# A two-layer streaming encoder: the first tile's mixer and outputs alone, the second tile's beside 21 early gate/up units

## The edit

The first tile's mixer runs with no norms merged in, and the first tile's outputs follow it with nothing beside them. The two gain loads (post-mixer and pre-FFN) move behind the third mixer turn. The second tile's four norms, its whole mixer and the norms of the second half become one lane beside the gate/up slots of the first tile. There are 21 early units instead of 17; 9 are kept as before, so 12 are loaded again instead of 8. The later segment of gate/up slots has 46 slots instead of 54, and the second half's outputs still begin at slot 44 of it.

```diff
-EARLY = 17
+GAINS_AFTER = 2
+OTHER_AHEAD = 0
+OTHER_BESIDE = (0, 0, 0, 0, 0, 0, 0, 0)
+EARLY = 21
 KEPT = 9
...
+TILE_LINE = "xa0 cv0 th1 | ri1 | cg0 ex1 ix1 sq1 pp0 | hs0 | bg0 bx1 ge1 sc0 | ga1 yl1"
...
-        norms = self.blocks([("n", 0, 0, b) for b in range(4, NB)], ahead=3)
         self.room = range(NTMP, NTMPALL)
-        turns = self.even_units(0, [(j, t) for t in range(2) for j in range(4)], ALONE_LINE)
         setup = iter(range(SETUP_PARTS))
-        for i in range(4):
-            for k, piece in enumerate(turns.pop(0)):
+        for i, turn in enumerate(self.even_units(0, [(j, 0) for j in range(4)], ALONE_LINE)):
+            for piece in turn:
                 piece()
...
-                if NORM_EVERY[k]:
-                    next(norms, None)
-            if i == 1:
-                self.set_gain(POST_MIX, 0)
+            if i == GAINS_AFTER:
+                self.set_gain(POST_MIX, 0, ("pe", self.n["pe"]))
                 self.set_gain(PRE_FFN, 0)
+        self.banks_for_mixer_and_outputs()
+        other = self.blocks([("n", 0, 0, b) for b in range(4, NB)], lag=NORM_LAG)
+        for i in range(OTHER_AHEAD):
+            next(other)
+        for i, _ in enumerate(self.blocks([("o", 0, 0, b) for b in range(4)])):
+            if OTHER_BESIDE[i]:
+                next(other, None)
         self.room = range(NTMPALL - 10, NTMPALL)
-        for piece in turns.pop(0):
-            piece()
-        self.banks_for_mixer_and_outputs()
-        outs = self.blocks([("o", 0, 0, b) for b in range(4)])
-        pieces = [piece for turn in turns for piece in turn]
-        for _ in range(AHEAD_OF_OUTS):
-            pieces.pop(0)()
-        for _ in outs:
-            for _ in range(PER_OUT):
-                pieces.pop(0)()
+        pieces = [piece for turn in self.even_units(0, [(j, 1) for j in range(4)], TILE_LINE) for piece in turn]
         self.banks_for_mixing()
...
-        self.beside((0, 0), first, [(self.merge((self.run(pieces), len(pieces)), (norms, NB + 1 + NORM_LAG)), len(pieces) + NB + 1 + NORM_LAG,
-                                     0, n - LAST_SLOTS)], stop=n - LAST_SLOTS)
+        left = 5 + NORM_LAG - OTHER_AHEAD - sum(OTHER_BESIDE)
+        lane = itertools.chain(other, self.merge((self.run(pieces), len(pieces)), (norms, NB + 1 + NORM_LAG)))
+        self.beside((0, 0), first, [(lane, left + len(pieces) + NB + 1 + NORM_LAG, 0, n - LAST_SLOTS)], stop=n - LAST_SLOTS)
...
-    def set_gain(self, slot, l):
-        self.add("gain", slot=slot, l=l, after=self.gain_xn[slot])
+    def set_gain(self, slot, l, behind=None):
+        self.add("gain", slot=slot, l=l, after=behind or self.gain_xn[slot])
```

## The computation

```python
def even_mixer(h, ...):                      # layer 0
    z = h @ w_in
    xa, ga, bg, cg, hs = split(z, ...)       # 512 columns each
    xa = causal_dwconv(xa, conv_w) + conv_b
    ya = rg_lru(xa, ...) * gelu(ga)          # a recurrence over positions
    yb = bg * causal_dwconv(cg * hs, sc_conv_w)
    return concatenate([ya, yb]) @ w_out

def swiglu(h, w_gate, w_up, w_down):
    return (silu(h @ w_gate) * (h @ w_up)) @ w_down

for layer in range(2):
    m = mixer(rms_norm(h, norm_mix_pre))
    h = h + rms_norm(m, norm_mix_post)
    f = swiglu(rms_norm(h, norm_ffn_pre), ...)
    h = h + rms_norm(f, norm_ffn_post)
```

## Baseline

| | |
|---|---|
| time, median of 3 runs | 1368.29 us (1367.59 to 1368.3) |
| the profiled execution | 1367.81 us, span of its slowest core 1366.2 us |
| TensorE matmuls, busy | 1307.5 us (96%) |
| VectorE, busy | 596.8 us (44%) |
| ScalarE, busy | 502.1 us (37%) |
| GpSimd, busy | 226.0 us (17%) |
| read from and written to memory | 259.87 MB, 33.55 MB |

### One profiled run, no edit

How to read it: one execution, slowest core, us unless ns; L and a number is a source line. 1 busy time by engine, 2 the same in 40 slices (tenths; PEclk the granted TensorE clock), 3 DMA queues, 4 the chain that set the end, 5 groups by cost and what they waited for, 6 DMA issues and landing times.

```text
span 1366.2 us, 18825 instructions; the slowest of 8 cores (1360.7 to 1366.2 us)
## 1 busy us (share of the span) xinstructions
PE 1307.5 (96%) x6448; PEld 602.7 (44%) x6448; DVE 596.8 (44%) x841; ACT 502.1 (37%) x759; POOL 226.0 (17%) x500
## 2 busy tenths in 40 slices
PE   3887999999999999999999999999999999999997
PEld 1333444444444444444444444444444444444443
DVE  3787645666664344423364335423354222221122
ACT  3667774576763332221143233221143201111110
POOL 3213212011022121011022113011022102000000
PEclk9998999999999999999999999999999999999999
DMA  9999997777488539844568429944468439962022
GB/s 209 191 168 206 208 184 176 139 123 124 85 227 181 148 92 185 140 77 78 101 184 185 138 88 169 156 72 84 85 176 182 129 108 170 170 103 50 30 94 93
DMA packets 52077, 188.09 MB, mean 138 GB/s; under 512 B 6032, under 2 KB 6160, under 8 KB 51728
## 3 DMA queue, kind: packets, MB, share of 16 engines
q0 software_dynamic: 29520, 106.57, 47.9%
q1 hardware_dynamic: 22320, 80.26, 17.8%
q10 hardware_dynamic: 144, 0.05, 0.0%
HBM read 259.87 MB, written 33.55 MB: 215 GB/s over the span
## 4 chain that ended last, share of the span: by engine, by line
PE 88%; DMA 5%; DVE 3%; issue 2%; POOL 1%; ACT 1%; DVEq 0%; SPq 0%; ACTq 0%; POOLq 0%
PE psum L868 43%; PE psum L933 22%; PE psum L877 11%; PE psum L921 7%; PE psum L901 2%; DMA wring<-w_sc 2%; PE psum L943 2%; DMA WORK<-x 1%; DMA wring<-w_dn 1%; DMA GAIN<-gains 1%; DVE WORK L1108 0%; DVE A L1194 0%; PE psum L911 0%; DVE psum L1103 0%; POOL STAT L1271 0%
## 5 line engine op out<-in xcount | busy, mean ns | idle before, releaser
L868 PE MATMUL psum<-XN,wring 128*128 128x512 bf16 x2816 | 634.2, 379 | 4.5 <-DVE A L1124 3.5
L868 PEld LDWEIGHTS psum<-XN,wring 128*128 128x128 bf16 x2816 | 273.6, 98 | 329.8 <-issue 6.8
L933 PE MATMUL psum<-wring,A 128*128 128x512 bf16 x1408 | 307.5, 379 | 0.6 <-DMA wring<-w_dn 0.6
L1124 DVE TENSOR_TENSOR A<-A,psum 128x512 bf16<-128x512 bf16 x176 | 120.3, 685 | 292.9 <-PE psum L868 282.4
L877 PE MATMUL psum<-XN,wring 128*128 128x512 bf16 x896 | 218.2, 393 | 15.0 <-DVE Y L1198 6.8
L983 ACT ACTIVATE A<-psum 128x512 bf16<-128x512 f32 x176 | 105.0, 597 | 315.9 <-PE psum L868 315.5
L933 PEld LDWEIGHTS psum<-wring,A 128*128 128x128 bf16 x1408 | 136.9, 98 | 163.0 <-issue 1.1
L1103 DVE TENSOR_TENSOR psum<-psum,GAIN 128x1024 f32<-128x1024 f32 x64 | 78.9, 1232 | 283.2 <-ACT WORKB L964 283.2
L964 ACT ACTIVATE WORKB<-psum 128x1024 bf16<-128x1024 f32 x64 | 65.5, 1024 | 341.9 <-PE psum L933 254.9
L877 PEld LDWEIGHTS psum<-XN,wring 128*128 128x128 bf16 x896 | 88.0, 101 | 127.7 <-issue 33.3
L921 PE MATMUL psum<-wring,Y 128*128 128x512 bf16 x512 | 116.1, 380 | 3.3 <-DVE Y L1172 3.3
(11 more groups left out here) (116 smaller groups left out, 604.4 us busy)
## 6 DMA issues: line engine op xcount, KB each, us to landing
wring<-w_gu POOLq DMA_DIRECT2D x96, 512.0 KB, 16.6
hbuf<-WORK SPq DMA_DIRECT2D x48, 512.0 KB, 4.1
WORK<-hbuf SPq DMA_DIRECT2D x48, 512.0 KB, 4.7
wring<-w_dn POOLq DMA_DIRECT2D x44, 512.0 KB, 6.5
WORK<-x SPq DMA_DIRECT2D x32, 512.0 KB, 10.5
wring<-w_outs POOLq DMA_DIRECT2D x20, 512.0 KB, 7.1
wring<-w_sc POOLq DMA_DIRECT2D x12, 768.0 KB, 27.6
out<-WORK SPq DMA_DIRECT2D x16, 512.0 KB, 2.9
```

What stands on the lines that cost most here:

```text
L868: ins = e.matmul(ps(s.bank), lhsT=W[:, c, s.up * P:(s.up + 1) * P], rhs=XN[s.half][:, c, toks(s.tile)], start=(c == 0), stop=(c == KC - 1))
L933: ins = e.matmul(ps(it.pair + q), lhsT=A[it.b // 4][:, c, blk(it.b % 4)], rhs=W[:, c % 2, q * NT:(q + 1) * NT], start=(c == 0), stop=(c == ...
L1124: e.tensor_tensor(out=a, in0=a, in1=ps(s.bank), op=ALU.mult).then_inc(sems["up"], 1)
```

## Forecast, written ahead of the run

TensorE was taken to bound nearly the whole span, with only the first 145 us having something to give. About 5 us gained there less 3 us given back later made about 2 us net: 1366 us, between 1353 and 1380.

## Timing with the edit

Slower: a run takes 2.7% more time than it did.

The changed kernel takes 1405.0 us (median of 3 runs, 1404.86 to 1405.19), against 1368.29 us before: a ratio of 1.0268, 95% interval 1.0255 to 1.0282, so 36.7 us slower. I had forecast 1366 us, between 1353 and 1380.

The account below looks back on a forecast made before the run.

Parts of the forecast that it names:

- the sum 107 + 31 + 2 = 140 us: First 145 us: gate/up start, second tile's remaining mixer projections and norms, and clock; 140 against 144.81 us, about 5 us gained.
- The mixer weight comes some 10 us sooner and the mixer is done near 79 us: First tile's mixer: inputs and gain loads leave the first weight loads; mixer, paced by VectorE, done near 79 instead of 96 us.
- Gate/up starts near 107 us: First gate/up slot, after the first tile's mixer and four lone outputs: near 107 us, where it started at 144.81 us.
- the way to a slower kernel: Lone outputs wait for inputs on a busy DMA, gate/up starts only near 118 us, time about 1378 us; chance of slower 0.37.
- summed 28: Between first tile's mixer and gate/up: four lone outputs about 18 us with a cold clock, then some 10 us of norm.
- 31 us of the second tile's mixer and norms follow beside the slots, at their matmuls' time: Beside first gate/up slots: 16 of 20 mixer projections at 1.73 us and the norms, done by 144.81 us before, about 31 us.
- Three microseconds are given back where the second half's outputs have two slots beside them: Second half's eight outputs, two slots beside them instead of ten: last up slot queues behind the last residual, 3 us lost.
- The 20 us wait of the kernel before: Chain of the first 145 us: a 20.02 us wait for the residual input, named where that stretch had something to give.

## Afterwards

### Why the prediction was wrong

**Main cause.** TensorE stood idle in the first 245 us. Its waits between 60 and 250 us sum to 49.9 us, against 17.3 in the kernel before, and with the 8 more gate/up slots ahead of it allowed for, the second tile's first output came 32.7 us late, of 36.7 us lost in all. Two runs divide this. Moving the second tile's four norms, and with them the loads of their inputs, behind the first tile's outputs costs about 19 us, as TensorE stops among the gate/up slots until they land: with these norms put back into the first tile's mixer, and the first tile's residual blocks loaded early, the kernel was at 1.0131 of the time before, with the early residual loads alone at 1.0271. Another 14 us lie between 1.0131 and the kernel before with 21 early units, at 1.0026; TensorE's waits are 26.3 us in the one and 16.0 in the other. The main difference of these two is that the second tile's mixer no longer stands beside the first tile's outputs, and I take that for the cause. It is not shown alone: the order of that mixer's steps and the time at which two gain loads and the residual loads are asked for differ too (the residual loads asked for early changed nothing in the kernel before, 0.9994). The 21 units themselves cost 3.6 us.

**The step that failed** is the sum 107 + 31 + 2 = 140 us: gate/up starts near 107 us, and what is left of the second tile's mixer and norms follows beside the slots at its matmuls' time, with 2 us for the clock. Gate/up started at 122.3 us. From there to the second tile's first output it took 122.9 us, while its 33 slots, 20 projections, 8 gate matmuls and 12 transposed blocks take about 99 us at full clock. So some 15 us came with the late start, and some 24 us of waits and lower clock with the lane for which I had put down 2.

**"The mixer weight comes some 10 us sooner and the mixer is done near 79 us": about right.** The weight landed at 36.5 instead of 44.1 us, and the last products of the first output started at 82.4.

**"Gate/up starts near 107 us": wrong, and the way to a slower kernel that I had named was incomplete.** It started at 122.3 us. I had named late residual loads on a busy DMA as the way to a slower kernel, and had put 118 us and 1378 us on it. Those loads were late indeed (22 us for the last one), but they were not the end of the chain: with them asked for early, gate/up started at 111.5 us, 26 us behind the last products of the first output where I had summed 28, and the time was the same, 1405.1 us. What I left out is that the second tile's inputs are asked for after the last lone store, on the same busy DMA, and that the transposes of these blocks stand in TensorE's order between the gate/up slots. A slot that needs none of them waits behind them all the same: after three slots TensorE stopped until 135.5 us. With the later weight loads held back until the outputs were through, so that these inputs met an emptier DMA, the second tile's first projection came at 129.5 instead of 144.9 us and the time fell by 9.4 us. "Beside the slots" was cover only for work whose data was there.

The Trainium skill's DMA: Bandwidth & Descriptors, in Issuing engines are not separate DMA queues, says that transfers started by different engines run on the same 16 DMA engines and interleave. The traces agree: SyncE's input blocks took 13.4 us in the median beside GpSimd's weight prefetch and 6.7 us where most of that was held back.

**"31 us of the second tile's mixer and norms follow beside the slots, at their matmuls' time": wrong.** From the second tile's first projection to its first output the changed kernel took 100.3 us. In it stand 27 slots and 20 projections of 1.73 us, 8 single matmuls of the recurrence's gates at 0.22 us and 8 transposed blocks of 0.45 us: about 87 us, so some 14 us went into waits (9.9 us) and lower clock. I had charged the lane nothing for the order in which ScalarE and VectorE reach its pieces. The piece of that chain at 171 us, changed kernel:

```profile
170.93 1.28 ACT L1012 ACT_TABLE_LOAD   x1
...
172.22 0.72 ACT L1012 ACTIVATE A<-A,QUART 128x512 f32<-128x512 f32 x1
...
172.96 1.28 ACT L982 ACT_TABLE_LOAD   x1
...
174.26 0.60 ACT L982 ACTIVATE A<-psum 128x512 bf16<-128x512 f32 x1
174.75 1.05 ACT L973 ACTIVATE WORKB<-WORK 128x1024 bf16<-128x1024 f32 x1
...
184.43 0.38 PE L884 MATMUL psum<-A,WRI 128*128 128x512 bf16 x1 [1.59 <-DVE Y L1197]
```

A square root of the mixer, a gate of the FFN and a norm's squares take turns on ScalarE, with a table load of 1.28 us ahead of the square root and another ahead of the gate (none ahead of the squares), and TensorE's next mixer matmuls wait for a VectorE product at the end of it. Leaving out most of the squares of the second half's norms shortened this stretch by 5.9 us. How the rest of its loss divides between table loads and the order of VectorE's passes no run told apart.

**"Three microseconds are given back where the second half's outputs have two slots beside them": about right in size.** The kernel before with 21 early units and nothing else lost 3.6 us, and in it TensorE waited 3.5 us for VectorE's residual passes of these outputs. That the number of slots is the reason is not shown: giving those outputs ten slots again, by packing the second half's mixer into 36 slots, gained nothing (1.0278), and there the wait was 3.8 us, behind a late load of x.

**The 20 us wait of the kernel before.** I had named the wait for the residual in its chain among what the first 145 us had to give. Loading that residual early in it gained nothing (0.9994); the second tile's mixer ran meanwhile. The change took that cover away, and I had put no price on it.

### What to carry to other kernels

When work is moved "beside" other work, look at what each moved step waits for and where it stands in the in-order queue of the engine that you want kept busy: one step whose data is late stops everything behind it, whoever needs it. Move the loads separately from the work, and early, and check the stretch in which they will land: here the late requests took 13.4 us in the median beside the weight prefetch and 6.7 us with most of it held back. A long wait in the chain is worth its idle time on the bounding engine, not its length: here one of 20.02 us was worth nothing. Before work that covers such a wait is moved away, put a price on the cover.

### What the runs showed of the hardware

Taking a wait off one transfer on a saturated DMA (share 1.02 from 100 to 122 us) passed it on to the next: with the residual loaded early, the four norm blocks behind it were taken up at 122.1, 127.4, 132.7 and 136.4 us, 4 to 5 us apart and 16 to 22 us after each was asked for. The two kinds of queue, by the page of the changed kernel:

```profile
q0 software_dynamic: 30096, 108.67, 50.7%
q1 hardware_dynamic: 22320, 80.26, 18.6%
```

With 1403.3 us of span, 108.67 MB in 50.7% of it are 153 GB/s of what was counted, and 80.26 MB in 18.6% are 307 GB/s; the first queue carries the weights, read as f32 and stored as bf16, the second the activations. The count of the first queue is that of the bytes stored. Four more weight loads than in the kernel before raised it from 106.57 to 108.67 MB, and the bytes read from memory from 259.87 to 264.06 MB, twice as much. So by bytes read the first queue moved about 305 GB/s (an estimate from these figures), much as the second: these converting loads were dear by what landed, not by what was read.

A change of table on ScalarE cost its load and hardly more. The Trainium skill's ScalarE: Activation LUTs, in What ACT_TABLE_LOAD costs, gives about 1283 ns for the load and about 1380 ns of drain with every switch, 2.66 us together. The load agrees, at 1.28 us; the drain does not show: the square root ended at 172.94 us, the load ran from 172.96 to 174.24 and the next function began at 174.26. Here the measurement decides, and the switch is 1.3 us.
